# MoE layers that gather normalised rows of X and modulate them behind the gather

## What was changed

ScalarE and TensorE no longer make rows out of hT. GpSimd stores the normalised X tiles to `h_rows` right after each is normalised. So the gathered rows are not modulated yet; scale and shift are applied behind the gather: for a layer's first expert while the turned rows leave their banks (eight operations on ScalarE and eight on VectorE), for the others in place on `xin`, sixteen operations of ScalarE per expert. GpSimd clears 32 partitions of the two gather buffers, waits for the first four stores before it changes X, and issues the first gather before its fourth tile instead of before its fifth. The weight stream's hold before entry 12 falls away; entry 14 (into hT) waits for the logits. One of pw2's four weight roundings moves from ScalarE to VectorE.

```diff
 COL96 = 96
+SHARES = ((0, CAP_S), (CAP_S, CAP_P))

...
         assert at["moe"] <= SCR, at["moe"]
-        rows = [xg[0], xg[1], deep[-2][:, 0:D], deep[-2][:, D:2 * D], deep[-1][:, 0:D]]
-        HELD = 2 * R + NDEEP - 2
-        IN_X = 2 * R + NDEEP + 1
+        IN_HT = 2 * R + NDEEP
+        IN_X = IN_HT + 1
         out_sb = [hT_flat[:, i * D:(i + 1) * D] for i in range(2)]
...
             sq_ready var_mm rstd_ready normed v_ready v_high v_low pw_high pw_low f_mm f_added ln_stat ln_normed x_ready
-            logits_mm lg_ready exp_ready aff_ready top_ready slots_ready hback_tr hback_ready z_stored rows_stored
+            logits_mm lg_ready exp_ready aff_ready top_ready slots_ready last_stored xin_mod xg_zero z_stored rows_stored
             row_ready xin_ready ent_done up_copied gq_ready silu_ready hid_ready hidT_ready out_ready scattered
...
                         sp.wait_ge(s["ent_done"], ENTRIES * L + i - NE + 1)
-                    if i == HELD:
-                        sp.wait_ge(s["rows_stored"], 16 * NT * (L + 1))
+                    if i == IN_HT:
+                        sp.wait_ge(s["logits_mm"], NT * (L + 1))
                     if i == IN_X:
...
                 b0 = gu_banks(E)
-                pe.wait_ge(s["xin_ready"], xin_count(E))
                 if E % EXPERTS == 0:
+                    pe.wait_ge(s["xin_ready"], xin_count(E))
                     pe.wait_ge(s["xin_act"], E // EXPERTS + 1)
+                else:
+                    pe.wait_ge(s["xin_mod"], 2 * KC * (E - E // EXPERTS))
                 if E >= 2:
...
-                def rows_back(n):
-
-                    t, h = n // 2, n % 2
-                    if n >= 4:
-                        pe.wait_ge(s["hback_ready"], 10 * L + n - 3)
-                    for i in range(4):
-                        ins = pe.transpose(bank[n % 4][:, i * P:(i + 1) * P], hT[:, 4 * h + i, t * P:(t + 1) * P], ident)
-                    ins.then_inc(s["hback_tr"], 1)
-
                 turn(b, 0)
...
                 ins.then_inc(s["route_mm"], 1)
-                for n in range(2 * NT):
-                    rows_back(n)
-                pe.wait_ge(s["hback_ready"], 10 * L + 10)
                 gates(b, 0)
...
             pw2_high(0)
-            pw2_high(1)
             for k in range(KC):
...
+            def modulate(b, E):
+
+                act.wait_ge(s["xin_ready"], xin_count(E))
+                for k in range(KC):
+                    for part, (o, n) in enumerate(SHARES):
+                        scale, bias = turn_cols(b, k, NS * part)
+                        x = xin[E % 2][:, k, o:o + n]
+                        A(x, x, ACT.Identity, bias=bias, scale=scale).then_inc(s["xin_mod"], 1)
+
             def gate_rows(b):
...
                 A(lg, lg, ACT.Exp).then_inc(s["exp_ready"], 1)
-                for n in range(2 * NT):
-                    t, h = n // 2, n % 2
-                    act.wait_ge(s["hback_tr"], 10 * L + n + 1)
-                    A(rows[t][:, h * 512:(h + 1) * 512], bank[n % 4][:, :], ACT.Copy).then_inc(s["hback_ready"], 1)
-                    if h == 1:
-                        act.wait_ge(s["hback_ready"], 10 * L + n + 1)
-                        act.dma_start(h_rows[t * P:(t + 1) * P, :], rows[t]).then_inc(s["rows_stored"], 16)
                 gate_rows(b)
                 act.wait_ge(s["rows_tr"], 2 * L + 1)
-                A(xin[0][:, 0:4, 0:SLOTS], bank[6][:, 0:4 * SLOTS].rearrange("p (k c) -> p k c", c=SLOTS), ACT.Copy)\
-                    .then_inc(s["xin_act"], 1)
+                for k in range(4):
+                    for part, (o, n) in enumerate(SHARES):
+                        scale, bias = turn_cols(b, k, NS * part)
+                        ins = A(xin[0][:, k, o:o + n], bank[6][:, k * SLOTS + o:k * SLOTS + o + n], ACT.Identity, bias=bias, scale=scale)
+                        if (k, part) < (3, 1):
+                            step(ins)
+                        if (k, part) == (3, 0):
+                            step.sync()
+                ins.then_inc(s["xin_act"], 1)
                 for E in range(EXPERTS * L, EXPERTS * (L + 1)):
+                    if (E + 1) % EXPERTS:
+                        modulate(b, E + 1)
                     silu(E, 0)
...
                 pool.wait_ge(s["slots_ready"], 2 * (L + 1))
-                pool.wait_ge(s["rows_stored"], 16 * NT * (L + 1))
                 gather(16 * L)
...
+                L = b // 2
+                for t in range(NT):
+                    pool.wait_ge(s["ln_normed"], turn_n(b, t) + 1)
+                    pool.dma_start(h_rows[t * P:(t + 1) * P, :], X[:, t, :])\
+                        .then_inc(s["rows_stored" if t < NS else "last_stored"], 16)
+                for x in xg:
+                    nc.gpsimd.memset(x[64:96, :], 0.0).then_inc(s["xg_zero"], 1)
                 pool.wait_ge(s["ln_loaded"], 16 * b)
                 pool.wait_ge(s["turn_mm"], 2 * (turn_n(b, NS) + 1))
+                pool.wait_ge(s["rows_stored"], 16 * NS * (L + 1))
+                pool.wait_ge(s["xg_zero"], 2 * (L + 1))
                 for t in range(NT):
-                    if t == NS:
-                        first_gather(b // 2)
+                    if t == NS - 1:
+                        pool.wait_ge(s["last_stored"], 16 * (L + 1))
+                        first_gather(L)
                     pool_step(nc.gpsimd.tensor_tensor(X[:, t, :], X[:, t, :], ln_gb[:, 0, :], ALU.mult))
...
+            dve.wait_ge(s["pw_high"], 1)
+            V.tensor_copy(pw_h[0][:, 4:KC, :], ring[U_PW2 % R][:, HALF:2 * HALF].rearrange("p (k n) -> p k n", n=512))\
+             .then_inc(s["pw_high"], 1)
             pw2_low(0)
...
                 dve.wait_ge(s["rows_tr"], 2 * L + 2)
-                V.tensor_copy(xin[0][:, 4:KC, 0:SLOTS], bank[7][:, 0:4 * SLOTS].rearrange("p (k c) -> p k c", c=SLOTS))\
-                 .then_inc(s["xin_ready"], 1)
+                for k in range(4, KC):
+                    for part, (o, n) in enumerate(SHARES):
+                        scale, bias = turn_cols(b, k, NS * part)
+                        at_k = (k - 4) * SLOTS + o
+                        ins = V.tensor_scalar(xin[0][:, k, o:o + n], bank[7][:, at_k:at_k + n], scale, bias, ALU.mult, ALU.add)
+                        if (k, part) < (KC - 1, 1):
+                            step(ins)
+                        if (k, part) == (KC - 1, 0):
+                            step.sync()
+                ins.then_inc(s["xin_ready"], 1)
                 rows_turned(E0 + 1)
```

## What the kernel has to compute

```python
hp = yp * (1 + sc_fp) + sh_fp
hs = ys * (1 + sc_fs) + sh_fs
...
def ec_moe(h, router_w, w_gate, w_up, w_down):
    T = h.shape[0]
    cap = EC_CAPACITY_FACTOR * T // N_EXPERTS
    aff = jax.nn.softmax((h @ router_w).astype(jnp.float32), axis=-1)
    gates, idx = lax.top_k(aff.T, cap)
    xin = h[idx]
    hid = jax.nn.silu(jnp.einsum("ecd,edf->ecf", xin, w_gate)) * jnp.einsum("ecd,edf->ecf", xin, w_up)
    out = jnp.einsum("ecf,efd->ecd", hid, w_down) * gates[..., None].astype(h.dtype)
    return jnp.zeros_like(h).at[idx.reshape(-1)].add(out.reshape(-1, h.shape[-1]))
```

## Baseline

| what | us |
|---|---|
| time, median of 3 (2113.75 to 2120.33) | 2114.54 |
| profiled execution, its own time | 2114.84 |
| its span | 2113.0 |
| TensorE busy | 2001.4 (95%) |
| VectorE busy | 1311.9 (62%) |
| ScalarE busy | 484.3 (23%) |
| GpSimd busy | 206.9 (10%) |
| slot numbers and gates ready, first layer (end of VectorE's chain) | 369.93 |
| first expert matmul, first layer | 382.74 |
| slot numbers and gates ready, second layer | 1560.55 |
| first expert matmul, second layer | 1582.00 |

### Profiler output for the unedited kernel

The page is one execution under the profiler, slowest core; times in us unless marked ns, Lnnn a source line. Parts: engine busy times, 40 slices in busy tenths (PEclk is TensorE's granted clock), DMA queues, the critical chain, the costliest instruction groups (busy, mean ns, idle before and its releaser), DMA issues.

```text
span 2113.0 us, 37584 instructions
## 1 busy us (share of the span) xinstructions
PE 2001.4 (95%) x16152; PEld 1251.9 (59%) x16152; DVE 1311.9 (62%) x2437; ACT 484.3 (23%) x1108; POOL 206.9 (10%) x172
## 2 busy tenths in 40 slices
PE   8999888899999999998999998999959999999998
PEld 5555467246556444588797797887743565554434
DVE  1999977355456446477784785766945446545536
ACT  2122354000000000166354245235330000000003
POOL 1000004100000000000201101111050000000000
PEclk9999799999999999989999999999979999999999
DMA  8356815999999999911124122231299999999995
GB/s 356 140 199 244 375 56 239 381 407 396 396 401 401 395 394 407 378 51 70 41 99 90 60 80 70 100 81 30 99 373 410 395 394 408 394 394 403 399 402 207
DMA packets 85462, 560.79 MB, mean 265 GB/s; under 512 B 9328, under 2 KB 14464, under 8 KB 29360
## 3 DMA queue, kind: packets, MB, share of 16 engines
q1 hardware_dynamic: 71744, 509.41, 60.0%
q0 software_dynamic: 12112, 43.74, 7.8%
q10 hardware_dynamic: 1440, 5.24, 0.6%
HBM read 523.49 MB, written 34.87 MB: 264 GB/s over the span
## 4 chain that ended last, share of the span: by engine, by line
PE 75%; DMA 11%; DVE 7%; ACT 5%; issue 2%; SPq 0%; ACTq 0%; DVEq 0%; POOLq 0%
PE bank L815 16%; PE bank L817 11%; DMA scr<-w_moe 6%; PE bank L846 4%; PE bank L850 4%; PE bank L1013 3%; PE bank L1014 3%; PE bank L1016 3%; PE bank L613 3%; PE bank L853 3%; DVE scr L1952 2%; DMA ring<-w_stream 2%; ACT scr L1683 2%; DMA hT<-w_moe 2%; PE bank L1141 1%
## 5 line engine op out<-in xcount | busy, mean ns | idle before, releaser
L2018 DVE STREAM_TRANSPOSE scr<-scr 32x256 f32<-32x256 f32 x360 | 156.7, 435 | 341.8 <-DMA scr<-h_rows,slot_i 331.3
L815 PE MATMUL bank<-scr 128*16 128x512 f32 (+1 forms) x1872 | 271.7, 592 | 3.4 <-DMA scr<-w_moe 3.4
L817 PE MATMUL bank<-scr 128*32 128x512 f32 (+1 forms) x624 | 271.5, 592 | 0.0
L1443 ACT ACTIVATE tmp<-bank 80x512 f32<-80x512 f32 x64 | 34.4, 587 | 924.3 <-PE bank L817 924.3
L815 PE MATMUL bank<-ring,scr 128*32 128x512 f32 (+1 forms) x1656 | 244.5, 599 | 1.2 <-DVE scr L2162 1.2
L817 PE MATMUL bank<-ring,scr 128*32 128x512 f32 x552 | 244.3, 599 | 0.0
L1952 DVE SCALAR_TENSOR_TENSOR scr<-scr,par 128x490 f32<-128x490 f32 (+14 forms) x240 | 176.7, 797 | 2.1
L2018 DVE STREAM_TRANSPOSE scr<-tmp 32x256 f32<-32x256 f32 x384 | 167.1, 435 | 12.2
L846 PE MATMUL bank<-scr 128*32 128x512 f32 (+1 forms) x816 | 140.3, 592 | 1.2 <-DMA scr<-w_moe 1.2
L850 PE MATMUL bank<-scr 128*32 128x256 f32 x544 | 139.7, 379 | 0.0
L815 PEld LDWEIGHTS bank<-scr 128*16 128x16 f32 (+1 forms) x1872 | 74.2, 106 | 103.4 <-issue 84.2
(11 more groups left out here) (363 smaller groups left out, 4312.1 us busy)
## 6 DMA issues: line engine op xcount, KB each, us to landing
scr<-w_moe SPq DMA_DIRECT2D x172, 1024.0 KB, 26.9
ring<-w_moe SPq DMA_DIRECT2D x132, 1024.0 KB, 25.8
ring<-w_stream SPq DMA_DIRECT2D x38, 2048.0 KB, 9.8
X<-w_moe SPq DMA_DIRECT2D x40, 1024.0 KB, 26.3
hT<-w_moe SPq DMA_DIRECT2D x20, 1024.0 KB, 26.3
ln_gb<-w_moe SPq DMA_DIRECT2D x20, 1024.0 KB, 25.6
ring<-w_stream SPq DMA_DIRECT2D x11, 1024.0 KB, 5.2
X<-z_rows SPq DMA_DIRECT2D x15, 512.0 KB, 22.8
```

Of the source, the lines that this page charges most:

```text
L815: pe.matmul(bank[b0 + i][g:g + m, :], xin[E % 2][:, k, g:g + m], w[:, i * 512:(i + 1) * 512], start=(k == 0), stop=(k == KC - 1))
L817: ins = pe.matmul(bank[b0 + i][96:96 + n, :], xin[E % 2][:, k, o:o + n], w[:, 3 * 512:4 * 512], start=(k == 0), stop=(k == KC - 1))
L2018: V.transpose(dst[q:q + 32, :, o:o + 32], src[o:o + 32, :].rearrange("p (k c) -> p k c", c=P)[:, :, q:q + 32]).then_inc(done, 1)
```

## Expected

The prediction took the expert weight stream to bound the kernel around each MoE layer. It summed 2114.5 - 1.8 (conv stage) + 1.5 (first layer) - 7 (second layer) = 2107.2 us, 8 times in 10 between 2101.5 and 2113.

## Timing with the edit

Slower: a run takes 1.2% more time than it did.

The changed kernel takes 2141.16 us (median of 4 runs, 2139.76 to 2143.01) against 2114.14 us before: ratio 1.0121, 95% interval 1.0105 to 1.0137, so 27 us slower. The forecast was 2107.2 us.

The account below looks back on a forecast made before the run.

Parts of the forecast that it names:

- The modulation of the later experts sits in ScalarE's idle time and hides: Each MoE layer: modulating the later experts' rows falls in ScalarE's idle time and hides behind the weight stream; no cost counted.
- The weight stream is the limit, and an earlier first matmul buys little: MoE layers: expert weight stream bounds, DMA share 1.02; a layer ends when its last entries land, whatever the first matmul gains.
- First layer: loads into X 2 us later, the layer +1.5 us: First layer: two GpSimd tiles follow the gather instead of one, loads into X near 386 instead of 384.23; +1.5 us.
- 5.67 us for each tile of GpSimd's work: First layer: each of the two GpSimd tiles after the gather takes 5.67 us, so the last z store is issued near 382.5.
- The 0.5 us that it took off for entries freed by TensorE: First layer: of about 2 us later release, 0.5 us is saved because TensorE has freed entries by then.
- Second layer: loads into X 6.5 us earlier, the layer -7 us: Second layer: gather without its 10.87 us wait, loads into X near 1577 instead of 1583.54; -6.5 us, with the ramp -7.
- The shorter landing: Second layer: the last z store, issued at about 1573, lands faster, so the loads into X go near 1577.
- The first expert's modulation delays the first matmul by 1 to 1.5 us a layer: Start of each layer: eight small operations on each of two engines delay the first matmul 1 to 1.5 us, hidden behind the stream.
- The stores of X queue and hold GpSimd up: Slower case: X stores queue behind expert loads, both layers release some 5 us later; about 2122 us with modulation exposed; slower 0.05.
- Conv stage, -1.8 us: Conv stage: one of two 3.71 us roundings on ScalarE's chain moves to VectorE, which idles later there; -1.8 us.
- The sum of 7 us gained: Whole kernel: conv stage -1.8, first layer +1.5, second layer -7 us, from 2114.5 to 2107.2 us.

## Afterwards

### Why the prediction was wrong

The main cause of the measured loss (2114.14 to 2141.16 us) is a serial loop over GpSimd, the DMA queues, VectorE and ScalarE, once per expert, into which the change put 5.1 us of modulation: scatter, gather, block transposes, modulation, silu, gating, transposes of hid, evacuation of the result, next scatter. With the first silu (0.5 us) behind it and VectorE's copies (2.1 us) beside it, it made VectorE wait 3.46 us for the silu, where it had not waited before. The loop went from 29.7 us per expert (30.96 us less 1.3 us of waiting for TensorE) to 33.2 and 33.3 us on average in the two layers, past the 30.96 us that TensorE needs. The first experts of a layer absorb part of the difference: in the first layer TensorE did not wait for the modulation before 520 us. So the 13 steps of 2.3 us, 30 us in all, made the stretch from a layer's first expert matmul to its last gate/up matmul 21 and 22 us longer.

Point by point:

- *The modulation of the later experts sits in ScalarE's idle time and hides.* This step failed, and it alone turned the sign. ScalarE was idle nearly all the time, 10.76 us busy in 300 (the first row below), but its idle time was not free: the modulation stands ahead of the silus in ScalarE's program and cannot start before the next expert's rows are turned, just when the silus are due. Those have VectorE's gating, transposes and evacuation behind them, and then the next gather. Proof from both sides: with the two silus ahead of the modulation, the same work took 2110.44 us (ratio to before 0.9966). And the kernel before, with sixteen idle ScalarE operations of 5.09 us in all put at that place behind a wait for the turned rows, took 2147.05 us (1.0134). With the same wait and sixteen operations of 2.12 us in all it took 2118.72 us (1.0006).
- *The loss could have been seen before.* In the profile of before VectorE waited only 1.3 us on average for TensorE in a period of 30.96 us, and 12.5 us for each gather (125.1 us for ten). The wait for the gather, on an engine that seemed half idle, was the sign that the gather was in the loop. The prediction read the idle time and not the spare time.
- *The cost of the modulation.* The prediction gave it no duration. It is 0.32 us per operation, 16 operations per expert, 5.1 us. With half as many operations (2.87 us, the prompt rows scaled and shifted as sample rows) the kernel took 2108.2 us, and VectorE waited 1.24 us for the silu, which used up the 1.3 us that the loop had to spare. What is above the spare time is paid once per expert, less what the first experts of a layer absorb.
- *The weight stream is the limit, and an earlier first matmul buys little.* This held, but only where the loop is out of the way. With the silus first, the second layer's first expert matmul came 56.6 - 46.3 = 10.3 us earlier than before, counted from the layer's first weight loads, but its last gate/up matmul only 535.1 - 529.8 = 5.3 us earlier. In between TensorE waited 4.6 us for weights instead of 1.8, which is part of the difference.
- *First layer: loads into X 2 us later, the layer +1.5 us.* Counted from the slot numbers, from which the prediction counts, they went after 14.3 us before, 16.2 us in the changed kernel and 15.6 us with the silus first: 1.9 and 1.3 us later, about as forecast. But the slot numbers themselves came 1.2 us earlier, which the prediction did not have. Counted from the first loads the loads into X therefore went at 384.23 - 338.57 = 45.7 us before and at 386.22 - 340.49 = 45.7 us with the silus first. The last gate/up matmul came 1.1 us later by that count. The prediction's 5.67 us for each tile of GpSimd's work stand in none of the rows it names; the traces have the stores 5.7 us apart. The 0.5 us that it took off for entries freed by TensorE are isolated by no run.
- *Second layer: loads into X 6.5 us earlier, the layer -7 us.* Counted from the first loads they went at 1583.54 - 1525.39 = 58.2 us before and at 1581.61 - 1529.81 = 51.8 us with the silus first, 6.4 us earlier. That the number matches is partly luck. Counted from the slot numbers the gain is 22.99 - 17.94 = 5.05 us (4.2 us in the changed kernel), and another 1.3 us came from earlier slot numbers. The gather went 0.8 us behind the slot numbers and the last store 12.6 us behind them, as forecast. The shorter landing did not come: from that store to the loads were 5.4 and 6.2 us, against 6.1 before and the 4 forecast.
- *The first expert's modulation delays the first matmul by 1 to 1.5 us a layer.* VectorE's part took 2.03 us instead of 0.49, and TensorE waited 2.3 us for it instead of 0.6: 1.7 us, a little more than forecast.
- *The stores of X queue and hold GpSimd up.* This was the way to a slower kernel that the prediction named. It did not happen: GpSimd waited 0.85 us for these stores in the second layer and not at all in the first.
- *Conv stage, -1.8 us.* From the start of the rounding to the start of the reciprocal root's last step it was 276.72 - 258.55 = 18.2 us before and 272.53 - 256.68 = 15.9 us after: 2.3 us, the right step and about the right size. With the silus first it was 14.2 us, with the other variants of the changed kernel 15.8.
- *The sum of 7 us gained.* With the loop cut, by the silus' order, by an earlier gather (2110.39 us) or by leaving the modulation out (2111.08 us), the ratios are 0.9966, 0.9965 and 0.9961: 7 to 8 us below the kernel before. The sum was right for those kernels and not for the one that was built. Its terms (-1.8 us for the conv stage, +1.5 and -7 for the layers) measured -2.3 us in the changed kernel and +1.1 and -5.3 us with the silus first, so their errors partly cancel. The range, up to 2113 us, had no room for a lost step of this kind, and the slower case was looked for in the stream and not in the experts' loop.

Busy time in the middle of the first layer, before and after (stretch, us, TensorE, its weight loads, VectorE, ScalarE, GpSimd, PEclk, DMA share, GB/s):

```profile
450.00:750.00 300.00, 300.00 (x3279) 163.55 (x3275) 162.32 (x340) 10.76 (x20) 22.13 (x19) 1.00 1.02 400
```

```profile
450.00:750.00 300.00, 291.69 (x3137) 135.06 (x3133) 147.15 (x310) 54.41 (x162) 21.02 (x18) 0.99 1.02 399
```

TensorE was busy 300 us of 300 before, and 291.69 of 300 after, with waits for the modulation of up to 2.5 us. The Trainium skill (Perfetto Trace Analysis, Optimization Strategy) asks to find the gaps on the engine that one is optimising for and what blocks it there. In the changed kernel that leads to the modulation; before the change the sign stood on VectorE, since TensorE had no gap yet.

### What to carry to other kernels

Before work is put on an idle engine inside a repeated stage, trace the loop from one iteration to the next over all engines and queues, and read its spare time from the places where it waits for the bounding engine (here 1.3 us of 30.96): that, not the busy share, is what may be added to it. Place work that a later iteration needs behind work that the current loop is waiting for. In these traces ScalarE ran its operations in program order, so the one that waited for data held back those behind it: in the changed kernel the first silu started 622.49 - 617.50 = 5.0 us after VectorE had turned the next rows, and with the silus first it started before they were all turned. A gather issued behind the previous scatter ties the two into a loop, and issuing it one step earlier cut it here (2141.16 to 2110.39 us).

### What the runs showed of the hardware

In these kernels ScalarE's small operations cost by their operands more than by their size. Sixteen of 128x64 and 128x16 took 5.08 to 5.09 us with per-partition scale and bias (median 406 to 408 ns each, 0.32 us from one to the next) and 2.12 us with constants (median 220 ns, 0.13 us from one to the next). Eight of 128x80 with both operands took 2.87 us. The Trainium skill (ScalarE: Activation LUTs, What ACT_TABLE_LOAD costs) gives 186 ns plus 0.833 ns a column with constants, 93 ns more for each per-partition operand, and an overlap of 93 ns back to back. An estimate by that page for a pair of 64 and 16 columns is 312 ns an operation with both operands and 126 ns with none. The traces agree: 5.08 us / 16 = 318 ns and 2.12 us / 16 = 132 ns.

A gather of 80 rows took 8.2 and 8.4 us at the start of the two layers in the kernel before and 10.5 us (median of 12) in the middle of a layer. The DMA engines' share was 1.00 and 0.95 during the first two, at 350 and 330 GB/s, and 1.02 at 400 GB/s in the middle of the layer; what makes the gather longer is not shown. The longer gather is a third of the loop.
